# The last two down units of a feed-forward block interleaved by output quarters, and the next block's second weight split moved behind the norm's high parts

### Which function is being tuned?

```python
def swiglu(h, w_gate, w_up, w_down):
    return (jax.nn.silu(h @ w_gate) * (h @ w_up)) @ w_down
...
    for layer in range(DEPTH):
        i = layer // 2
        h = rms_norm(x, ffn1_norm[layer])
        x = x + 0.5 * swiglu(h, ffn1_w_gate[layer], ffn1_w_up[layer], ffn1_w_down[layer])
        h = rms_norm(x, mix_norm[layer])
        if layer % 2 == 0:
            x = x + even_mixer(h, even_w_in[i], a_q_norm[i], a_k_norm[i], b_sink[i],
                               even_w_out[i], rope1, rope_axial)
        else:
            x = x + odd_mixer(h, odd_w_qkv[i], c_rel_bias[i], odd_w_out[i], rows)
        h = rms_norm(x, ffn2_norm[layer])
        x = x + 0.5 * swiglu(h, ffn2_w_gate[layer], ffn2_w_up[layer], ffn2_w_down[layer])
    return rms_norm(x, final_norm)
...
        h = _causal_depthwise_conv(x @ w_up[l], conv_w[l], conv_b[l])
        a, u = jnp.split(h, 2, axis=-1)
        ffn = (jax.nn.gelu(a, approximate=False) * u) @ w_down[l]
        x = _layer_norm(DEEPNORM_ALPHA * x + ffn, ln_ffn_g[l], ln_ffn_b[l])
```

### Which lines change?

The last but one and the last down unit become one function, `down_pair`: quarters 0 to 2 of the first, then the wait for the last input, quarters 0 to 2 of the second with two transpositions between, quarter 3 of the first, the third transposition, quarter 3 of the second. The loop over the steps is one shorter. The slot of the last but one unit is released after its quarter 3. The high split of the next block's second unit leaves the end of the feed-forward block's ScalarE work: where a `LateNorm` follows it stands behind the norm's four high parts, and before `n_emb` it stands behind the work of the final norm. The low split in the middle of the low parts (`early_split`, before the even projection) is gone; it now follows them.

```diff
-        def down_unit(pe, n, first, last_unit, i=0, between=None):
-            hi, lo = (gu_last_hi, gu_last_lo) if last_unit else (gu_hi, gu_lo)
...
+        def down_quarter(pe, n, q, gu, first, last, i=0):
+            hi, lo = gu
+            a, b = down_view(w_hi[n % RING]), down_view(w_lo[n % RING])
+            tb, half = QUARTERS[q]
+            for k in range(2):
+                m = three(pe.matmul, PS[:, 4 + 2 * tb + half, :],
+                          hi[:, k, tb * P:(tb + 1) * P], lo[:, k, tb * P:(tb + 1) * P],
+                          a[:, k, half * 512:(half + 1) * 512], b[:, k, half * 512:(half + 1) * 512],
+                          first and k == 0, last and k == 1)
+            return m
...
+        def down_pair(pe, n, gu_wait, after):
+            pe.wait_ge(w_lo_ready, n + 1)
+            for q in range(3):
+                down_quarter(pe, n, q, (gu_hi, gu_lo), False, False)
+            gu_wait(pe)
+            pe.wait_ge(w_lo_ready, n + 2)
+            for q in range(3):
+                down_quarter(pe, n + 1, q, (gu_last_hi, gu_last_lo), False, True).then_inc(bank_done, 1)
+                if q:
+                    after(pe, q - 1)
+            down_quarter(pe, n, 3, (gu_hi, gu_lo), False, False).then_inc(w_released, 1)
+            after(pe, 2)
+            down_quarter(pe, n + 1, 3, (gu_last_hi, gu_last_lo), False, True).then_inc(w_released, 1)
...
                 for q in range(4):
                     self.act_hi(act, q)
+                if self.second_hi:
+                    split_hi(act, self.second_unit)
                 for q in range(1, 4):
                     self.act_square(act, q)
...
                 for n in self.lo_after.get(q, ()):
-                    if n == 3 and self.early_split:
-                        split_lo(dve, self.second_unit)
                     self.dve_lo(dve, n)
...
             def dve(self, dve):
-                if not self.early_split:
-                    split_lo(dve, self.second_unit)
+                split_lo(dve, self.second_unit)
                 self.dve_rs(dve)
...
-                with pe.Fori(0, FF_STEPS - 2) as i:
+                with pe.Fori(0, FF_STEPS - 3) as i:
...
-                down_unit(pe, u + 3 * FF_STEPS - 1, False, True, between=None if following is None else turns)
-                if following is not None:
-                    following.pe_turn(pe, 2)
+                down_pair(pe, u + 7 + 3 * i, gu_wait, after)
...
                 self.act_step(act, FF_STEPS - 1, False)
-                split_hi(act, self.u0 + 3 * FF_STEPS + 1)
...
-        n_mix_0 = LateNorm(1, first_unit["even_in"] + 1, 16, wides=None, early_split=True, **after_ffn)
+        n_mix_0 = LateNorm(1, first_unit["even_in"] + 1, 16, wides=None, **after_ffn)
...
             final_norms.act(act)
+            split_hi(act, n_emb.second_unit)
             n_emb.act(act)
```

More of the change, by code:

```diff
@@ L586, in tok_quarters @@
                 last.then_inc(w_released, 1)
-        def down_unit(pe, n, first, last_unit, i=0, between=None):
-            hi, lo = (gu_last_hi, gu_last_lo) if last_unit else (gu_hi, gu_lo)
-            slot = n % RING
-            pe.wait_ge(w_lo_ready, 3 * i + (n + 1))
[L594 to L606, removed]
+        def down_quarter(pe, n, q, gu, first, last, i=0):
[8 more added lines that the diff above has]
+            return m
@@ new lines, in down_unit @@
+        def down_unit(pe, n, first, i=0):
+            pe.wait_ge(w_lo_ready, 3 * i + (n + 1))
+            for q in range(4):
+                m = down_quarter(pe, n, q, (gu_hi, gu_lo), first, False, i)
+            m.then_inc(w_released, 1)
+        def down_pair(pe, n, gu_wait, after):
[11 more added lines that the diff above has]
+            down_quarter(pe, n + 1, 3, (gu_last_hi, gu_last_lo), False, True).then_inc(w_released, 1)
@@ L651, in build, with __init__ @@
             wide_ready = sem("late_wide_ready")
-            def __init__(self, at, second_unit, gain, banks, wides, lo_after, early_split=False, wide_bank=3):
-                self.at, self.second_unit, self.banks, self.early_split = at, second_unit, banks, early_split
+            def __init__(self, at, second_unit, gain, banks, wides, lo_after, second_hi=False, wide_bank=3):
+                self.at, self.second_unit, self.banks, self.second_hi = at, second_unit, banks, second_hi
                 self.gain, self.wides, self.lo_after, self.wide_bank = gain, wides, lo_after, wide_bank
@@ L874, in pe @@
                 pe.wait_ge(self.gulo_done, self.b + 1)
-                down_unit(pe, u + 4, True, False)
-                with pe.Fori(0, FF_STEPS - 2) as i:
+                down_unit(pe, u + 4, True)
+                with pe.Fori(0, FF_STEPS - 3) as i:
                     self.up(pe, u + 5, 0, i, i + 2)
@@ L879, in pe, with gu_wait, after @@
                     pe.wait_ge(self.gulo_done, i + (self.b + 2))
[L880 to L885, removed]
-                down_unit(pe, u + 3 * FF_STEPS - 1, False, True, between=None if following is None else turns)
-                if following is not None:
-                    following.pe_turn(pe, 2)
+                    down_unit(pe, u + 7, False, i)
+                i = FF_STEPS - 3
+                self.up(pe, u + 5 + 3 * i, 0, 0, i + 2)
+                self.up(pe, u + 6 + 3 * i, 1, 0, i + 2)
+                pe.wait_ge(self.gulo_done, i + (self.b + 2))
+                def gu_wait(pe):
+                    pe.wait_ge(self.gulo_done, self.b + FF_STEPS)
+                def after(pe, q):
+                    if following is not None:
+                        following.pe_turn(pe, q)
+                down_pair(pe, u + 7 + 3 * i, gu_wait, after)
             def up(self, pe, n, which, i, free, between=None):
@@ L2314, in dve @@
                     dve.tensor_tensor(x, x, hg_gate[:, tb, :], ALU.mult).then_inc(self.norm.normed, 1)
-        after_ffn = dict(banks=(2, 3, 1, 2), lo_after={1: [0], 2: [1], 3: [2, 3]})
-        ffn_after_ffn = dict(banks=(2, 3, 4, 6), lo_after=after_ffn["lo_after"], wide_bank=4)
+        after_ffn = dict(banks=(2, 3, 1, 2), lo_after={1: [0], 2: [1], 3: [2, 3]}, second_hi=True)
+        ffn_after_ffn = dict(banks=(2, 3, 4, 6), lo_after=after_ffn["lo_after"], second_hi=True, wide_bank=4)
         after_out = dict(banks=(2, 3, 4, 5), lo_after={2: [0, 1], 3: [2, 3]}, wide_bank=4)
         n_ffn1_0 = LateNorm(0, first_unit["ffn1_0"] + 1, 0, wides=1, **after_out)
-        n_mix_0 = LateNorm(1, first_unit["even_in"] + 1, 16, wides=None, early_split=True, **after_ffn)
+        n_mix_0 = LateNorm(1, first_unit["even_in"] + 1, 16, wides=None, **after_ffn)
         n_ffn2_0 = LateNorm(2, first_unit["ffn2_0"] + 1, 32, wides=2, **after_out)
```

### What does the profiler show before the change?

The page is one execution under the profiler, slowest core; times in us unless marked ns, Lnnn a source line. Parts: engine busy times, 40 slices in busy tenths (PEclk is TensorE's granted clock), DMA queues, the critical chain, the costliest instruction groups (busy, mean ns, idle before and its releaser), DMA issues.

```text
span 1348.4 us, 19615 instructions
## 1 busy us (share of the span) xinstructions
PE 1307.7 (97%) x7440; PEld 1135.3 (84%) x7440; DVE 944.8 (70%) x1230; ACT 731.2 (54%) x1002; POOL 154.3 (11%) x142
## 2 busy tenths in 40 slices
PE   8999999699999999999999999999999999999996
PEld 7888887588888888888898888888889988888884
DVE  6666676769766676666676767666678778777777
ACT  6444456876444455444566765444447443556662
POOL 2200003258300000000022210000003110000000
PEclk9999999799999999999999999999999999999998
DMA  8755544055655546555543356555533343455650
GB/s 282 225 187 187 189 154 157 32 165 185 218 187 187 187 156 218 187 187 187 187 157 125 126 173 218 187 187 188 185 126 101 118 157 125 156 188 198 205 188 31
DMA packets 165426, 229.25 MB, mean 170 GB/s; under 512 B 4028, under 2 KB 135355, under 8 KB 165249
## 3 DMA queue, kind: packets, MB, share of 16 engines
q1 hardware_dynamic: 163120, 221.33, 50.0%
q0 software_dynamic: 2160, 7.24, 1.9%
q10 hardware_dynamic: 96, 0.02, 0.0%
HBM read 227.53 MB, written 1.05 MB: 170 GB/s over the span
## 4 chain that ended last, share of the span: by engine, by line
PE 87%; DVE 7%; ACT 3%; issue 2%; POOL 0%; DMA 0%; SPq 0%; DVEq 0%; ACTq 0%
PE ps L431 27%; PE ps L438 14%; PE ps L377 13%; PE ps L378 12%; PE ps L379 12%; DVE w_lo L307 3%; PE ps L537 1%; ACT w_hi L299 1%; PE ps L678 1%; PE ps L1382 1%; PE ps L2216 1%; PE ps L1345 1%; DMA x_tok<-in_x_dram 0%; ACT p_sb L1452 0%; PE ps L544 0%
## 5 line engine op out<-in xcount | busy, mean ns | idle before, releaser
L307 DVE TENSOR_TENSOR w_lo<-raw,w_hi 128x2048 fp32r<-128x2048 f32 x208 | 483.0, 2324 | 100.4 <-ACT w_hi L299 99.8
L431 PE MATMUL ps<-h_both,w_hi 128*128 128x512 f32 x1744 | 418.7, 391 | 1.1 <-DVE h_both L714 0.7
L299 ACT ACTIVATE w_hi<-raw 128x2048 fp32r<-128x2048 f32 x208 | 396.6, 1908 | 22.7 <-PE ps L379 21.1
L431 PEld LDWEIGHTS ps<-h_both,w_hi 128*128 128x128 f32 x1744 | 323.4, 188 | 66.5 <-DVE h_both L714 1.3
L438 PEld LDWEIGHTS ps<-h_both,w_lo 128*128 128x128 f32 x1744 | 224.6, 191 | 8.9
L438 PE MATMUL ps<-h_both,w_lo 128*128 128x256 f32 x1744 | 228.1, 283 | 0.0
L901 ACT ACTIVATE s_sb<-ps 128x512 f32<-128x512 f32 x88 | 52.6, 598 | 231.1 <-PE ps L438 231.1
L377 PE MATMUL ps<-w_hi,gu_hi 128*128 128x512 f32 x400 | 156.4, 391 | 0.8 <-DVE w_lo L307 0.8
L378 PE MATMUL ps<-w_hi,gu_lo 128*128 128x512 f32 x400 | 156.2, 390 | 0.0
L379 PE MATMUL ps<-w_lo,gu_hi 128*128 128x512 f32 x400 | 155.6, 389 | 0.0
L907 DVE TENSOR_TENSOR s_sb<-ps,s_sb 128x512 f32<-128x512 f32 x88 | 60.7, 690 | 103.2 <-ACT s_sb L901 103.2
(11 more groups left out here) (343 smaller groups left out, 1677.1 us busy)
## 6 DMA issues: line engine op xcount, KB each, us to landing
raw<-in_ffn_w_up_dram SPq DMA_DIRECT2D x44, 1024.0 KB, 5.3
raw<-in_ffn_w_down_dram SPq DMA_DIRECT2D x44, 1024.0 KB, 4.8
raw<-in_ffn_w_gate_dram SPq DMA_DIRECT2D x43, 1024.0 KB, 5.3
raw<-in_w_up_dram SPq DMA_DIRECT2D x22, 1024.0 KB, 5.0
raw<-in_w_in_dram SPq DMA_DIRECT2D x14, 1024.0 KB, 5.3
raw<-in_odd_w_qkv_dram SPq DMA_DIRECT2D x12, 1024.0 KB, 5.0
raw<-in_w_down_dram SPq DMA_DIRECT2D x11, 1024.0 KB, 4.9
raw<-in_even_w_in_dram SPq DMA_DIRECT2D x4, 1024.0 KB, 5.1
```

Source lines behind the costliest of these rows:

```text
L299: act.activation(w_hi[slot][:, :], raw[slot][:, :], ACT.Copy).then_inc(w_hi_ready, 1)
L307: dve.tensor_tensor(w_lo[slot][:, :], raw[slot][:, :], w_hi[slot][:, :].bitcast(F32), ALU.subtract).then_inc(w_lo_ready, 1)
L431: pe.matmul(PS[:, bank, :], a[:, k, t * P:(t + 1) * P], h_both[:, :, k, :], start=k == 0, stop=False, skip_group_check=True)
```

### How long did it take before?

| what | value |
|---|---|
| time, median of 3 runs | 1349.9 us (1349.9 to 1350.62) |
| span of the profiled execution, first to last instruction | 1348.4 us |
| TensorE (PE) busy | 1307.7 us, 97% |
| VectorE (DVE) busy | 944.8 us, 70% |
| ScalarE (ACT) busy | 731.2 us, 54% |
| DMA, mean | 170 GB/s |
| chain that ended last | PE 87%, DVE 7%, ACT 3%, issue 2% |
| mean granted TensorE clock | 0.992 of full speed |

### What did the forecast say?

The prediction took TensorE to set the pace where the change acts; added waits of 3.5 + 2.9 + 0.9 + 1.3 = 8.6 us, less 1.6 us for mixer slack, gave 1357 us, range 1353 to 1360.5.

### What happened to the run time?

The kernel now needs 0.81% more time.

The changed kernel takes 1360.92 us, the median of five runs (1360.45 to 1364.05), against 1349.9 us before (1349.04 to 1352.47). The ratio is 1.0081, with a 95% interval of 1.0071 to 1.0092: it is slower by 11 us (9.6 to 12.4).

A forecast was written before the change was run, and what follows sets the result against it.

The forecast's parts named there:

- TensorE sets the pace, and quarters that are final earlier free nothing.: Last two down units: same matmuls reordered; output quarters 0 to 2 final one quarter earlier, which does not free TensorE's limit.
- The first transposition waits for a residual update that stands behind a weight split on VectorE; three blocks, +3.5 us.: Norms behind three blocks: first transposition, now after five quarters, waits some 1.1 us for VectorE's update; about +3.5 us in all.
- The later wait of about 0.3 us at the third transposition: Same norms: the third transposition waits again for a chain of two engines, about 0.3 us; part of the +3.5 us.
- The second split waits behind the fourth high part: 2.9 us in the even projection, 0.9 in the odd.: Second units: even projection's waits about 2.9 us, odd projection's about 0.9 us more, next feed-forward block's not at all.
- The last block's end, where TensorE waits for the product's low part: +1.3 us.: Last block: one quarter less precedes TensorE's existing 1.31 us wait and one more follows it, +1.3 us at the end.
- I take off 1.6 us for slack in the mixers: Mixers: TensorE waits for VectorE there anyway, so 1.6 us is deducted from the summed delay of 8.6 us.

### Why was the prediction right in direction and too small?

The forecast was 1357 us, 7.1 us slower, with a range to 1360.5; measured were 1360.92 us, 11 us slower. **The main cause of the loss is that neither half of the change takes away a wait that held TensorE up, and both add to its waits: three of them, for the residual update, for the second weight split and for the last product's low part, grew from 2.1 to 8.5 us in the profiles, whose spans differ by 10.7 us.** The two halves weigh about the same: with the order of the quarters as changed but the second split put forward by one step, the kernel was 6.2 us slower than before; with the old order and the split as changed, 5.3 us slower; with both as changed, 11.

- *TensorE sets the pace, and quarters that are final earlier free nothing.* Right. TensorE was busy for 97% of the span before; with the new order in four blocks, the last block in its old order and the second split put forward to just ahead of the fourth high part, the kernel was 2.4 us slower (0.7 to 4.1), not faster.
- *The first transposition waits for a residual update that stands behind a weight split on VectorE; three blocks, +3.5 us.* Right in its mechanism, and 0.9 us too large. The split ran from 187.59 to about 189.8 us, the update followed without a gap, and TensorE idled until 190.60. Behind the three blocks that such a norm follows, the same matmuls start 0.8, 0.85 and 0.95 us later, 2.6 us together. The later wait of about 0.3 us at the third transposition, which the sum also held, does not show in the first block.
- *The second split waits behind the fourth high part: 2.9 us in the even projection, 0.9 in the odd.* Right. TensorE waited 2.60 us there; against the kernel before the second units start 2.8 and 0.7 us later for it, and the next feed-forward block, as forecast, does not. When the split stood one step further forward, ScalarE did it in the time in which it waited for the fourth transposition, and the 2.8 us were gone.
- *The last block's end, where TensorE waits for the product's low part: +1.3 us.* **This step failed in its size: it measured 2.9 us.** The wait for the product's low part grew as foreseen, from 1.31 to 2.67 us. Then the granted clock fell to 0.50 for 3.4 us, and eight matmuls started 0.43 instead of 0.23 us apart, which is 1.6 us more. With the last block alone in its old order the wait was 1.31 us again, the clock stayed at 1.00, and the kernel took 3.6 us less than the change by their ratios. The forecast had no term for the clock.
- *"I take off 1.6 us for slack in the mixers", because TensorE waits for VectorE there anyway.* **This step failed: the mixers gave nothing back.** Across the odd mixer and the recurrence the delay shrank in none of the five changed kernels' traces by more than 0.05 us: in the change itself 6.5 us in the odd projection are 6.4 us late in the recurrence, with the old order of the quarters 5.4 and 5.4. For the even mixer the clean comparison is with the two runs that spent 13.7 us of it at half clock, as the kernel before did: with the last block alone in its old order 3.6 us became 4.0, and with the split forward as well 0.9 became 1.0. The three other traces had 6.8 to 10.2 us at half clock there, and their delay moved both ways (0.8 to −0.6 with the split forward alone, 2.8 to 4.7 with the old order). The likely reason is that a mixer's own chain of engines starts from the late matmuls and is late with them. Without this deduction the sum was 8.6 us.

The waits and the last block's end come to 2.6 + 2.8 + 0.7 + 2.9 = 9.0 us. That the undeducted sum of 8.6 us is so near is in part luck: 0.9 us too much for the transpositions stands against 1.6 us too little for the last block. In the profile the last matmul stands 12.0 us late; the rest is 0.4 us across the even mixer and 2.6 us at 1104 us, where the clock fell to 0.50 for 6.8 us. The program up to there does not decide that stretch: of two kernels that are the same up to the last block (split forward, and split forward with the last block's old order), one has such a stretch at 1101 us and the other does not. Whether the change makes it more frequent is not shown. Nor is it shown what the stretch near 206 us, which the forecast also lacked, cost in the end: it delayed the matmuls by 1.7 us in the changed kernel, which then ran 6.8 us fewer at half clock in the mixer than the kernel before, and the run without it, with the last block in its old order, was as late behind the mixer (4.0 us).

The medians differ by 2 us more than these 9.0. The clock is a candidate: the five timed executions of the change had a mean granted clock of 0.988, the 28 of the kernel before that ran beside the experiments 0.990, and among those 28 an execution took about 0.8 us longer for each 0.001 less. By estimate that is some 1.6 us; but the stretch in the last block, counted above, is part of the lower clock, so the remainder stays open.

### What carries over to other kernels?

Before making a result available earlier, look at who consumes it first: if that engine is busy with something else just then, as VectorE was with a weight split, the earlier result only makes the others wait at a place where they did not wait before. A preparation that an engine can do while it waits for a partner belongs ahead of that wait in its order, not behind it: here the same 1.9 us of ScalarE cost nothing ahead of the fourth high part and 2.8 us behind it. And do not count idle time of the pacing engine in a later stage as a reserve for a delay before you know that what it waits for there does not itself start from the delayed work: here 6.5 us of delay in the odd projection were still 6.4 us late in the recurrence.

### What did the hardware show unexpectedly?

The granted TensorE clock fell to half behind waits far shorter than the work around them, but not each time. Behind the wait of about 2.6 us in the even projection it fell in two of the three runs that had it; in the last block it fell in both runs with a wait of 2.67 us and in none of the four with 1.31 us. The view by windows of the run that only put the second split one step forward (1356.77 us) shows a further stretch in the odd mixer and full speed at 1104 us:

```profile
766.20:769.40 3.20, 3.20 (x17) 2.59 (x14) 1.56 (x9) 1.22 (x5) 0.00 (x0) 0.50 0.94 319
1104.20:1110.90 6.70, 6.70 (x41) 5.86 (x40) 6.64 (x7) 2.14 (x2) 3.83 (x3) 1.00 1.03 361
```

while the run that also put the last block back to its old order (1354.39 us), the same program up to that block, had it the other way round, with full speed at 766 us and a stretch at 1101 us:

```profile
766.20:769.40 3.20, 2.79 (x20) 2.38 (x21) 1.69 (x9) 0.97 (x4) 0.15 (x1) 1.00 0.88 277
1101.10:1104.40 3.30, 2.94 (x7) 2.40 (x8) 3.30 (x4) 3.28 (x3) 0.00 (x0) 0.50 0.72 225
```

The Trainium skill, "TensorE: Matmul & The Clock Gate", section "What's actually happening", says that the array's clock is gated by how busy the engine has been of late, with two levels, 1.2 and 2.4 GHz. The two levels agree with these windows (0.50 and 1.00); why the same wait is followed by a fall in one run and not in the next, no run here shows. One such stretch moved the matmuls behind it by 1.4 us (at 766 and 1101 us) to 2.6 us (at 1104 us) in these profiles, so a difference of that size between two single profiles is no evidence by itself; it is read from medians, or from the start of the same matmul before and behind a stretch.
